# Rows of every third expert unit from the ninth on: added on the chip in place of a scatter to memory

### Which function is being tuned?

```python
    gates = jnp.sum(jax.nn.one_hot(eidx, N_EXPERTS, dtype=f32) * wsel[..., None], axis=-2).astype(h.dtype)

    def expert(acc, e):
        wg, wu, wd, ge = e
        y = (jax.nn.silu(x2 @ wg) * (x2 @ wu)) @ wd
        return acc + ge[:, None] * y, None

    routed, _ = lax.scan(expert, jnp.zeros_like(x2), (p['expert_wg'], p['expert_wu'], p['expert_wd'], gates.T))
    shared = (jax.nn.silu(x2 @ p['shared_wg']) * (x2 @ p['shared_wu'])) @ p['shared_wd']
    return (routed + shared).reshape(h.shape)
```

### What was edited?

`IN_PLACE` is the list of units whose rows are added on the chip. It grows from the last unit alone to units 8, 11, 14, ..., 32 (counted from 0): nine units. The scatters of the eight new ones are no longer issued. All eight are pairs (P).

```diff
-IN_PLACE = (N_UNIT - 1,)
+IN_PLACE = tuple(range(8, N_UNIT, 3))
```

### What did one profiled run look like?

One profiled execution on the slowest core, in us unless ns is written; L12 is line 12 of the kernel. 1 busy time (PEld: TensorE's weight loads), 2 busy tenths in 40 slices (PEclk: granted clock), 3 DMA queues, 4 the chain that ended last, 5 costly groups with the idle time before them and its releaser, 6 DMA issues.

```text
span 1082.2 us, 17893 instructions
## 1 busy us (share of the span) xinstructions
PE 903.9 (84%) x7254; PEld 484.8 (45%) x7254; DVE 363.3 (34%) x908; ACT 219.7 (20%) x457; POOL 141.1 (13%) x143
## 2 busy tenths in 40 slices
PE   4799998998999899999999795959594959593786
PEld 1364454557887774555544342424242424241222
DVE  1105486767363743452222211112121212110118
ACT  2212544233241322311111111111010101010102
POOL 0001004511060200000111101010110101010000
PEclk9899998999899899989999998879797979796988
DMA  9972549000302118283699999999999899999985
GB/s 371 392 301 103 195 185 335 30 1 3 123 15 90 71 37 314 76 346 112 248 416 417 425 411 424 368 426 382 427 377 424 351 423 378 412 383 388 381 321 216
DMA packets 48052, 300.39 MB, mean 278 GB/s; under 512 B 11398, under 2 KB 13190, under 8 KB 27088
## 3 DMA queue, kind: packets, MB, share of 16 engines
q1 hardware_dynamic: 38320, 280.19, 65.3%
q0 software_dynamic: 9648, 19.03, 4.7%
HBM read 294.33 MB, written 30.18 MB: 300 GB/s over the span
## 4 chain that ended last, share of the span: by engine, by line
PE 65%; DMA 23%; DVE 8%; issue 2%; ACT 1%; SPq 1%; DVEq 0%; ACTq 0%
PE ps L1834 59%; DMA arena<-in_w 18%; PE ps L1837 6%; DMA arena<-in_w_in 2%; DMA arena<-in_wd 2%; DMA arena<-in_w_ada 1%; DVE arena L1250 1%; DVE arena L1479 1%; DVE arena L1516 0%; DVE arena L1813 0%; DVE arena L488 0%; SPq L618 0%; DVE arena L1538 0%; DVE arena L1805 0%; DVE early L1815 0%
## 5 line engine op out<-in xcount | busy, mean ns | idle before, releaser
L1834 PE MATMUL ps<-arena 64*64 64x32 f32 (+10 forms) x5918 | 705.3, 385 | 139.0 <-DMA arena<-in_w 103.1
L1834 PEld LDWEIGHTS ps<-arena 64*64 64x64 f32 (+4 forms) x5918 | 339.8, 149 | 442.0 <-issue 374.9
L1582 DVE TENSOR_TENSOR arena<-arena,ps 128x256 f32<-128x256 f32 x36 | 15.2, 421 | 327.9 <-ACT arena L1101 327.9
L1101 ACT ACTIVATE arena<-ps 128x256 f32<-128x256 f32 x36 | 13.8, 384 | 342.6 <-PE ps L1834 342.6
L1837 PEld LDWEIGHTS ps<-const,arena 128*128 128x128 f32 x486 | 61.2, 171 | 47.1 <-issue 38.7
L1837 PE MATMUL ps<-const,arena 128*128 128x128 f32 x486 | 77.9, 291 | 3.3 <-DVE arena L1582 1.0
L1250 DVE SCALAR_TENSOR_TENSOR arena<-ps,col,arena 128x127 f32<-128x127 f32 (+1 forms) x60 | 24.9, 414 | 66.6 <-ACT arena L870 64.6
L759 POOL DMA_INDIRECT expert_rows<-modrow,arena x16 | 17.0, 1061 | 225.3 <-DVE arena L1720 155.4
L759 POOL DMA_INDIRECT expert_rows<-arena x16 | 17.5, 1094 | 215.1 <-DVE arena L1720 169.7
L1834 PE MATMUL ps<-arena,small 128*32 128x512 f32 x192 | 27.9, 671 | 16.3 <-DMA arena<-in_w_ada 16.3
L1834 PE MATMUL ps<-arena,early 64*128 64x384 f32 (+4 forms) x82 | 31.0, 512 | 4.6 <-DVE arena L1260 2.4
(11 more groups left out here) (237 smaller groups left out, 640.8 us busy)
## 6 DMA issues: line engine op xcount, KB each, us to landing
arena<-in_w SPq DMA_DIRECT2D x64, 2048.0 KB, 22.0
arena<-in_wd SPq DMA_DIRECT2D x64, 1024.0 KB, 20.5
arena<-in_w_ada SPq DMA_DIRECT2D x24, 1024.0 KB, 6.9
expert_rows<-in_c_zero SPq DMA_DIRECT2D x1, 9216.0 KB, 35.9
arena<-expert_rows SPq DMA_DIRECT2D x6, 1536.0 KB, 15.6
arena<-in_w_in SPq DMA_DIRECT2D x3, 2048.0 KB, 20.6
arena<-in_w_out SPq DMA_DIRECT2D x8, 512.0 KB, 5.4
arena<-mod_scratch SPq DMA_DIRECT2D x7, 512.0 KB, 8.8
```

Of the source, the lines that this page charges most:

```text
L1582: dve.tensor_tensor(hid[n % 2], sgl[n % 2], ps[:, 2 + n % 2, FF:2 * FF], ALU.mult).then_inc(sem("hid"), 1)
L1834: return pe.matmul(out, lhsT, rhs, start=start, stop=stop, skip_group_check=True)
```

### How fast was the old version?

| what | us |
|---|---|
| median of 3 runs | 1086.17 (1082.12 to 1086.49) |
| the profiled execution | 1084.04, span 1082.2 |
| TensorE matmuls busy | 903.9 (84% of the span) |
| VectorE busy | 363.3 (34%) |
| ScalarE busy | 219.7 (20%) |
| GpSimd busy | 141.1 (13%) |

### What happened to the run time?

New time over old: 0.9865, so faster.

The kernel with the change takes 1068.22 us (median of 4 runs, 1065.54 to 1071.88) against 1085.32 us before (4 runs). The ratio is 0.9865, 95% interval 0.9841 to 0.989, so some 15 us less (17 between the medians). The profiled execution of after has a span of 1070.1 us (before 1082.2).

The account below looks back on a forecast made before the run. The prediction took the stream of expert weights as the bound where the change acts. Removed scatters gave -5 us and the added products hid in TensorE's wait at no cost: 1081.5 us, range 1073 to 1093.

Parts of the forecast that it names:

- 6 us of DMA time: Weight stream: dropping eight scatters frees some 2.4 MB, 6 us of DMA time, nearly all counted: -5 us.
- 48 products and adds, 6 to 8 us a group, for nothing: Single's up projection: added products take 6 to 8 us a group, but TensorE's 11 us wait a group shrinks instead.
- The load behind the delayed step stands in a queue anyway: Next triple's weight load, issued behind the single's up projection: some 15 us behind other transfers, so later issue costs nothing.
- The feared 1100 to 1120 us: Emptier queue, chain holds each group's delay: 5 of 7 us in eight groups gives 1120, half 1100; slower had 0.21.

### Why was the prediction wrong?

The forecast was 1081.5 us (1073 to 1093), a gain of 5 us by the scatters' share of DMA time, with the added products free. The kernel took 1068.22 us, ratio 0.9865 (0.9841 to 0.989). The direction was right, and so was that the added products hide in TensorE's wait for weights. The worth of the removed scatters was off by about three times: 5 us were counted, and 14 measured.

**The cause.** The weight stream bounds the expert units, and its pace is set by where the routed rows lie among the partitions, beside their bytes. A unit's rows fill slots (a window of 128 for a single expert, of 64 for each of a pair), and each window was packed from its first slot up, so gathers and scatters fell on the same partitions each time. With the scatters of the eight pairs left out and nothing added, the kernel took 1069.6 us, ratio 0.9869: the gain of the change, for 2.35 MB that at the stream's 422 GB/s are 5.6 us. With every scatter kept and the rows of singles and pairs merely packed from the far end of their windows, it took 1067.46 us, ratio 0.9852 (0.9815 to 0.9888). With both, the ratio was 0.9807 (0.9778 to 0.9836): once the rows lie elsewhere, the scatters are worth some 5 us, about their bytes.

**Removed: "6 us of DMA time", of which 5 were counted.** This is the step that failed. The bytes were estimated well (2.4 MB, measured 2.35), but their time was taken from the busy share of the DMA queues, a mean over 16 engines, and the weights are there only when the last part of a load has landed. The parts do not land together. The kernel counts sixteen landings for each weight load; before, the thirteenth came 6.1 us ahead of the last (median over the loads of seven groups of three units), 5.2 us with the scatters left out and nothing added, 4.3 us after the change, and 3.8 us with the rows at the far end; it was also 5.4 us with some weight loads sent later, at the pace of before, so it follows the pace only roughly. The trace before held a sign of it: in one up projection of a triple (a unit of three experts) the DMA busy share faded from full to nothing over some 5 us (mean 0.81 in 834.0 to 843.6 us) instead of stopping at once. The sign alone is not enough: with the products added and the scatters kept the share in that place was 1.00, and the pace changed little. From one triple to the next it took 52.53 us before and 50.74 after, 1.79 us less, where the bytes of a pair's scatter are 0.7 us. That the place of the rows sets the pace was shown by moving them; that it does so by filling some engines more than others is argued from the late landings, as the load of each engine was not seen. Packing from the far end also turned the order of the rows round, and no run parts the two.

**Added: 48 products and adds, 6 to 8 us a group, for nothing.** Right, in size and in effect. A single's up projection with the products grew from 7.03 to 14.76 us, 1.35 us of it a wait for the one-hot matrices. TensorE's wait for the triples' weights fell from 103.1 to 43.7 us and paid for it. With the products added and the scatters kept the kernel was not slower but a little faster, 1078.55 us, ratio 0.9958 (0.9935 to 0.9981).

**The load behind the delayed step stands in a queue anyway.** Right, though the sum read 3 MB where the load has 2: at 374 GB/s that is 5.6 us of its 23.11, so it stood some 17 us behind others and not 15. With the first three loads of that burst held back by 7 us in each group of the kernel before, and the other four by 2 to 4 us, the ratio was 1.0029 (1.0009 to 1.0048), 3 us in all. The feared 1100 to 1120 us, each group's delay in full or in half, was far off.

**The clock.** TensorE's mean granted clock over the seven groups rose from 0.87 to 0.97, while its waits for weights shrank. That is not where the time went: with the scatters dropped and no products the clock stayed at 0.87 and the gain was there; with the products and the scatters it was 0.95, and most of the gain was not.

**Open.** What the products bring by themselves, about 4 us. Later weight loads alone did not bring it, as far as they were made later. The triples' up projections are hardly shorter there (mean 8.9 against 9.0 us), so the clock explains at most a small part. The rows at the far end together with the products were not run.

### What carries over to other kernels?

When a stream of loads shares the DMA engines with row gathers and scatters that fill only part of a tile, ask which partitions those rows lie on, and do not price a scatter by its bytes over the full rate alone: here the same 2.35 MB were worth 14 us in one place and some 5 in another. If all of them pack their rows from slot 0, let some pack from the other end: here that was one small VectorE instruction in the making of a unit's list, and it brought as much as taking a quarter of the scatters away. Work on an engine that waits for the stream was free here, as the loads behind it still stood in a queue; hold a burst of loads back to find out.

### What did the runs show of the hardware?

- The place of rows (and with it their order in a transfer) is worth 1.5%: the same 300.39 MB in the same transfers, on other partitions, moved the pace from 52.53 to 51.06 us a group, and the DMA share over seven groups from 0.98 (400 GB/s) to 1.00 (411 GB/s).
- The sixteen landings of a weight load do not come together: before, the last three trailed, and the thirteenth came 6.1 us ahead of the last (median). With the rows at the far end that was 3.8 us.
- In slices of 0.25 us the DMA share of one stretch fades from full to nothing over some 5 us. In a slice of 40 us the same stretch reads 0.93 and looks nearly full.
- The triple's up projection, 64 instructions, takes 7.07 us where the granted clock is 1.00 (2.4 GHz) throughout, and 9.6 us at a mean of 0.74, where part of it ran at the lower level (1.2 GHz) after a wait of 13.57 us. The pace of the groups did not follow the clock: with the scatters dropped and no products it fell to 51.13 us at a mean clock of 0.87, as before.
